# Extra identity products on TensorE in the mixer's front steps and ahead of the output projection

## The diff under test

A function `keep_busy` issues products of the identity matrix with itself (128 x 128, fp32). In the front steps 1 to 11 of the tiles with m = 2 to 5, two such products follow the step's own work and go to bank 1; ahead of the waits for the output projection, twenty go to bank 3. Nobody reads what they write.

```diff
+            def keep_busy(out, count):
+
+                for _ in range(count):
+                    pe.matmul(out, ident[:], ident[:], start=True, stop=True)
+
             for step in range(-12, STEPS):
                 m, s = divmod(step + 12, 12)
                 if 0 <= step < len(UNITS):
@@
                 if m < NTILE:
                     front(m, s)
-
-
+                if 2 <= m <= 5 and s:
+                    keep_busy(bank[1][:, 0:P], 2)
+
+
+            keep_busy(bank[3][:, 0:P], 20)
             pieces_done(pe, ORDER[-1])
             pieces_done(pe, ORDER[-2])
             thirds = ((wt_hi, a_hi), (wt_lo, a_hi), (wt_hi, a_lo))
```

## The program it belongs to

```python
def _mixers(h, l, pos0, cache, p):
    z = h @ p["w_in"][l]
    zq, zkv, zkr, rq, rk, rv, rg, sq, sk, sv = jnp.split(z, splits, axis=-1)
    q = (rmsnorm(zq, p["g_q_norm"][l]) @ p["w_uq"][l]).reshape(B, L, MLA_HEADS, MLA_NOPE + MLA_ROPE)
    latent = rmsnorm(zkv, p["g_kv_norm"][l])
    k_rope = rope(zkr, pos)
    kv = (lat_all @ p["w_ukv"][l]).reshape(B, -1, MLA_HEADS, MLA_NOPE + MLA_V)
    ...  # A: softmax attention over latent keys, chunk mask
    ...  # B: retention with a running state and a swish gate
    ...  # C: stick-breaking attention
    mix = jnp.concatenate([mla_out, ret_out, sb_out], axis=-1) @ p["w_o"][l]

def _trunk(x, c, pos0, cache, p):
    h = rmsnorm(x, p["g_norm1"][l]) * (1.0 + sc1) + sh1
    mix, st = _mixers(h, l, pos0, lc, p)
    x = x + g1 * mix
    h = rmsnorm(x, p["g_norm2"][l]) * (1.0 + sc2) + sh2
    f, buf = _conv_ffn(h, prev, l, p)
    x = x + g2 * f
    y = rmsnorm(x, p["g_final"])
```

## Where the time went without the edit

| | us |
|---|---|
| median of 3 runs | 1794.67 |
| lowest to highest | 1792.85 to 1796.66 |
| profiled execution | 1798.01 |
| its span | 1796.3 |
| TensorE (PE) busy in the span | 1681.6 (94%) |
| VectorE (DVE) busy | 1060.7 (59%) |
| ScalarE (ACT) busy | 644.8 (36%) |
| mean granted TensorE clock | 0.964 of full |

### Its profile

How to read it: one execution, slowest core, us unless ns; L and a number is a source line. 1 busy time by engine, 2 the same in 40 slices (tenths; PEclk the granted TensorE clock), 3 DMA queues, 4 the chain that set the end, 5 groups by cost and what they waited for, 6 DMA issues and landing times.

```text
span 1796.3 us, 27959 instructions
## 1 busy us (share of the span) xinstructions
PE 1681.6 (94%) x10081; PEld 1503.0 (84%) x10081; DVE 1060.7 (59%) x2259; ACT 644.8 (36%) x1242; POOL 164.9 (9%) x220
## 2 busy tenths in 40 slices
PE   6699999889788999999899899999999999999996
PEld 3499999735566676677898899999999999999996
DVE  5843332247677766766424676666656565666657
ACT  7622211225455665667413422122212222212213
POOL 0011111122322222311000000000000000000000
PEclk8899999978889899999999999999999999999999
DMA  9264445421121101005410111111111111111002
GB/s 343 81 233 151 137 127 157 136 91 35 45 87 46 46 13 46 16 1 172 148 46 12 48 48 36 59 35 47 37 56 41 41 47 46 47 35 57 13 0 113
DMA packets 114423, 133.63 MB, mean 74 GB/s; under 512 B 15003, under 2 KB 91722, under 8 KB 113002
## 3 DMA queue, kind: packets, MB, share of 16 engines
q1 hardware_dynamic: 110953, 121.83, 21.2%
q0 software_dynamic: 3328, 10.73, 1.7%
q10 hardware_dynamic: 64, 0.07, 0.0%
HBM read 107.54 MB, written 27.29 MB: 75 GB/s over the span
## 4 chain that ended last, share of the span: by engine, by line
PE 84%; DVE 7%; ACT 5%; issue 3%; DMA 1%; SPq 0%; DVEq 0%; ACTq 0%; POOLq 0%
PE psum L1982 33%; PE psum L2041 15%; PE psum L1765 13%; PE psum L1953 5%; PE psum L1906 3%; PE psum L1850 2%; PE psum L1935 2%; PE psum L1910 2%; PE psum L1804 1%; PE psum L1799 1%; PE psum L1700 1%; PE psum L1831 1%; PE psum L1701 1%; DVE h_lo L1338 1%; PE psum L1990 1%
## 5 line engine op out<-in xcount | busy, mean ns | idle before, releaser
L1982 PE MATMUL psum<-act_hi,wt_parts 128*128 128x362 f32 (+1 forms) x2496 | 619.9, 330 | 13.3 <-DVE act_lo L1565 5.7
L1982 PEld LDWEIGHTS psum<-act_hi,wt_parts 128*128 128x128 f32 x2496 | 442.7, 189 | 19.7 <-issue 10.6
L1637 DVE SCALAR_TENSOR_TENSOR residual<-psum,mod,residual 128x364 f32<-128x364 f32 (+2 forms) x704 | 300.0, 496 | 257.5 <-PE psum L2041 257.4
L1982 PE MATMUL psum<-act_lo,wt_parts 128*128 128x362 f32 (+1 forms) x1248 | 408.9, 328 | 0.0
L2041 PE MATMUL psum<-u_hi,wt_parts 128*128 128x362 f32 (+1 forms) x1056 | 263.3, 331 | 3.0 <-issue 3.0
L1982 PEld LDWEIGHTS psum<-act_lo,wt_parts 128*128 128x128 f32 x1248 | 235.7, 189 | 0.0
L2041 PEld LDWEIGHTS psum<-u_hi,wt_parts 128*128 128x128 f32 x1056 | 188.1, 189 | 3.3 <-issue 3.3
L1765 PE MATMUL psum<-w_hi,h_hi 128*128 128x308 f32 (+1 forms) x576 | 177.0, 307 | 13.2 <-DVE h_lo L1338 12.1
L1765 PE MATMUL psum<-w_lo,h_hi 128*128 128x308 f32 (+1 forms) x576 | 176.4, 306 | 0.0
L1765 PE MATMUL psum<-w_hi,h_lo 128*128 128x308 f32 (+1 forms) x576 | 176.1, 306 | 0.0
L2041 PE MATMUL psum<-u_lo,wt_parts 128*128 128x364 f32 (+1 forms) x528 | 174.7, 331 | 0.0
(11 more groups left out here) (217 smaller groups left out, 2292.9 us busy)
## 6 DMA issues: line engine op xcount, KB each, us to landing
wt_raw<-in_w_up SPq DMA_DIRECT2D x44, 512.0 KB, 3.8
ada_raw<-in_w_ada SPq DMA_DIRECT2D x32, 512.0 KB, 4.1
wt_raw<-in_w_down SPq DMA_DIRECT2D x22, 512.0 KB, 4.4
w_raw<-in_w_in SPq DMA_DIRECT2D x16, 616.0 KB, 6.7
z_scratch<-z_out POOLq DMA_DIRECT2D x64, 154.0 KB, 2.3
z_in<-z_scratch SPq DMA_DIRECT2D x8, 1232.0 KB, 5.3
ada_first<-in_w_ada SPq DMA_DIRECT2D x16, 512.0 KB, 11.4
xT_scratch<-xT SPq DMA_DIRECT2D x1, 4352.0 KB, 15.9
```

Of the source, the lines that this page charges most:

```text
L1637: last = dve.scalar_tensor_tensor(out=res[:, d, a:b], in0=bank[4 + q % 4][:, a - CHUNKS[c][0]:b - CHUNKS[c][0]], scalar=mod[:, 40 + d, whi ...
L1982: last = pe.matmul(out[:, :b - a], ww[:, slot, P * k:P * k + P], aa[:, k, a:b], start=(k == 0 and m == 0), stop=(k == KT - 1 and m == 2))
```

## Timing with the edit

Run time went up by 0.8%.

With the products the kernel takes 1810.44 us (median; 1809.17 to 1813.96) against 1795.66 us before (four runs of each): a ratio of 1.008, 95% interval 1.0065 to 1.0095, so 0.8% slower. The profiled execution's span grew from 1796.3 to 1809.4 us, by 13.1 us.

The account below looks back on a forecast made before the run. The mixer stage was taken as an in-order TensorE stream meeting VectorE at each tile's start. Products +6 us (11 less 5 hidden), clock -1.5, projection -0.7: about +4 us, so 1798.5 us, range 1791 to 1804.

Parts of the forecast that it names:

- the price of a product: Tiles' added products: sixteen fp32 products took 2.00 us, so 88 cost 88 x 0.125 = 11 us.
- Hidden in waits: Four tiles with products: about 8 us TensorE idle behind each second step hides 5 us of products, leaving +6 us.
- The clock: Tile starts: the falls stay, as first products stand behind the wait; second tile's low stretch ends sooner, -1.5 us.
- The start of the projection: Output projection: twenty products (2.6 us) fit into 5.66 us idle; warm start could save 1.5 us, half counted, -0.7.
- The way to the other side: Four tile starts and projection's start: denser stream holds clock, about 2 us each, more products hide, 1790 us; faster 0.22.

## Review

### Why the prediction was wrong

- **The main cause.** The 88 products in the tiles (two in each of 44 steps) occupied TensorE for 19.4 us, in a stretch of 165.9 us in which it takes its work in order and had only 23.3 us of printed waits. With them alone the kernel took 1811.25 us against 1795.76; as transposes, at half the time each, 1800.89 us; with four in a step in place of two, 1824.81 us. The stretch that holds them grew by 9.4 us, which is the larger part of the 13.1 us in the trace; 3.6 us more arose in later tiles, which carry no such products and where the clock fell once more.
- **The step that failed: the price of a product.** The prediction read sixteen products in 2.00 us from a row of the trace before (line 1799, x16) and took 88 x 0.125 = 11 us. The row's x16 counts instructions, and an fp32 product is two: the source line makes eight products there, and in the trace after the two products of a step appear as x4. Each takes 0.22 us, so 88 take 19.4 us, 8 us more than was counted. The same slip is in the twenty at the projection: 0.13 us each, 2.6 us in all, where they took 4.63 us in forty records. Two pages of the Trainium skill bear on the price. "FP8 and Floating Point Precision", section "TensorE Precision Notes", counts four passes through the array for a true FP32 product. "TensorE: Matmul & The Clock Gate", section "Wait — 56ns, not 53.3ns?", gives 55.6 ns for a pass of 128 columns at full clock; four of these are an estimate of 0.222 us, and the trace agrees with 0.22 us for a product, though its two records do not show the passes.
- **Hidden in waits: 5 us said, some 5.7 us found.** The prediction let 5 of its 11 us go into TensorE's waits. The printed waits between the transposes of `zqn` in tile 2 and those in tile 6 (the wait of tile 6 among them), which bound the stretch with the products, sum to 23.3 us before and 17.6 us after. Those on VectorE's `rqdT` and `mixtok`, inside the tiles, shrank most. Before, and then after (engine, line, releaser, sum, times, longest):

```profile
PE psum L1872 <- DVE rqdT L1458: 2.4, 3, 1.3
PE psum L1953 <- DVE mixtok L1535: 2.4, 3, 1.4
```

```profile
PE psum L1872 <- DVE rqdT L1458: 1.3, 2, 0.9
PE psum L1953 <- DVE mixtok L1535: 0.6, 2, 0.3
```

- **The clock: right in place, too small in size.** It was said that the clock's falls at the tiles' starts would stay, since the products stand behind the wait there, and that tile 2 would come back sooner for 1.5 us. All four starts kept a fall. Time at the low level (granted clock 0.50, 1.2 GHz) went from 34.1 to 23.8 us at these starts, by 6.9 us in tile 2 and by 3.4 us in tile 4. Of these 6.9 us, 3.2 lie ahead of the first product, because the fall itself began later, and are not shown to be the products' doing. Inside the stretch that grew by 9.4 us the low time went from 29.4 to 21.7 us. The two products of a step take 0.86 us at the low level (455.25 to 456.11 us in the trace after) and 0.45 us at full clock, so 7.7 us less are worth up to some 3.8 us. The sum then closes: 19.4 - 5.7 - 3.8 = 9.9 us, against 9.4 us measured. The shares of waits and clock are worked out, not isolated by a run.
- **The start of the projection: a gain that came back.** The prediction gave a warm start there 0.7 us. Twenty products did hold the clock through the wait: the stretch from the last mixer transposes to the first sum of squares of the projection shrank from 20.33 to 18.75 us. But at the start of the MLP a second fall of the clock took it back: from the projection's first product to the first of the down projection, 157.1 us before and 157.0 us after. With the twenty alone the kernel took 1796.99 us against 1795.76, no difference.
- **What was not foreseen: 3.6 us where nothing was changed.** The prediction put the tiles behind the products at nothing. In tile 8, which has no such product, the clock now falls behind a wait of 2.59 us and stays low for 10.2 us; before, it held through one of 2.58 us. With the products in the tiles alone it fell behind 2.57 us, and with four products in a step it held through 2.57 us. The length of the wait is thus not what decides. The tile also comes at another time, which may be what decides, but no run isolates that; it stays open, and so does whether another delay would have kept the fall away. The Trainium skill's "TensorE: Matmul & The Clock Gate", section "What's actually happening", says that the activity monitor behind the clock runs free of the kernel, which would make such a fall a matter of timing; no run here shows it.
- **The way to the other side** was a clock that holds through all four tile starts and the projection's, at 1790 us. Of the four it held through none. Even with four products in a step, each of those tiles had 6.8 to 10.2 us at the low level.

### What to carry to other kernels

Check a row's count against the source before dividing by it: an fp32 product is two records and a transpose of the same shape one, so the price of an operation is the time from its start to the next one's, for a known number of source calls. Work that keeps TensorE's clock up must go where the engine waits; put into a full in-order stream it costs its length, less what the stream's waits take up (19.4 us put in here, 5.7 us of it in waits), and the clock's return is worth at most half of the low time that it saves. A gain of clock at one place can be spent by a fall at the next wait: follow it to the end of the kernel before counting it.

### What the runs showed of the hardware

An fp32 128x128 product takes 0.22 us at full clock in two records, a transpose of the same operand 0.11 us in one. The granted clock can fall or hold behind waits of the same 2.6 us (it fell in tile 8 with the products in the tiles alone and held there with four in a step, behind 2.57 us in both). In tiles 2 to 8 and behind them a fall lasted from 3.4 us to 13.7 us; the fall of 10.2 us in tile 8 went with 3.6 us more.
